# Unread fp32 products on TensorE ahead of the waits of block 2

### Which function is being tuned?

```python
def hybrid_mixer(x, w_in, ...):
    proj = x @ w_in
    gm_u, gm_v, q, k, v, g, a_lr = jnp.split(proj, [...], axis=-1)
    gm_u, gm_v = gelu(gm_u), gelu(gm_v)
    out_a = chunked_spatial_gating(gm_u, gm_v, gm_ws, gm_bs, gm_ln_g, gm_ln_b)
    log_a = log_sigmoid(a_lr @ gla_wa2 + gla_ba) / GLA_TAU
    o = gla_chunked(q, k, v, log_a)              # recurrent state over chunks of 64 tokens
    o = o * rsqrt(mean(square(o)) + RMS_EPS) * gla_norm_g
    out_b = o * silu(g)
    return jnp.concatenate([out_a, out_b], axis=-1) @ w_out

def second_block(x, ...):
    for layer in range(2):
        h = hybrid_mixer(x, ...)
        x = layer_norm(DEEPNORM_ALPHA * x + h, ln_mix_g[layer], ln_mix_b[layer])
        if layer == 0:
            f = swiglu(x, ffn_w_gate, ffn_w_up, ffn_w_down)      # width 2816
        else:
            f = moe_swiglu(x, router_w, e_gate, e_up, e_down)    # 8 experts, top 2, width 3584
        x = layer_norm(DEEPNORM_ALPHA * x + f, ln_ffn_g[layer], ln_ffn_b[layer])
    return x
```

### Which lines change?

A helper issues n products of the identity with the first 512 columns of the constants, plain fp32, into a PSUM bank that nobody reads before it is written anew. It waits for nothing and raises nothing. It is called in both layers of block 2: six at the start of the layer, two ahead of the wait for the states, four after the first half of y has been turned and ahead of the wait for its split, and six after the product with w_out.

```diff
--- before.py
+++ after.py
@@ -1942,9 +1942,15 @@
                 product(h_hi, h_lo, FF1 // P, 2, 20, before=before)
 
 
+            def keep_clock(n, b):
+
+                for _ in range(n):
+                    pe.matmul(b[:, :], ident, const[:, 0:512], start=True, stop=True)
+
             me.enter(1, 0)
             for layer in range(DEPTH):
                 g0, c0 = (0, 25)[layer], (0, 20)[layer]
+                keep_clock(6, bank[6])
                 before = turn_rows(x, normalised)
                 before[0, 6] = lambda: small_gates(g0)
 
@@ -1991,6 +1997,7 @@
                         op = pe.matmul(bank[tt][:, h * P:(h + 1) * P], ws_t[:, h, :], vn[:, tt, h * P:(h + 1) * P],
                                        start=True, stop=True)
                 op.then_inc(*me.up(s.spatial_full))
+                keep_clock(2, bank[5])
                 pe.wait_ge(*me.next(s.states_made))
                 for tt in range(TT):
                     for h in range(GH):
@@ -2003,7 +2010,10 @@
                         for i, (a, b) in enumerate(parts):
                             op = pe.matmul(bank[2 + tt][:, h * P:(h + 1) * P], a, b, start=i == 0, stop=i == len(parts) - 1)
                 op.then_inc(*me.up(s.lin_full))
-                product(x_hi, x_lo, KT, 2, g0 + 6, before=turn_rows(y, normalised))
+                before = turn_rows(y, normalised)
+                before[0, 0] = lambda: keep_clock(4, bank[6])
+                product(x_hi, x_lo, KT, 2, g0 + 6, before=before)
+                keep_clock(6, bank[6])
                 before = turn_rows(x, normalised)
                 if layer == 0:
                     def after_pair(c):
```

### What did one profiled run look like?

One profiled execution on the slowest core, in us unless ns is written; L12 is line 12 of the kernel. 1 busy time (PEld: TensorE's weight loads), 2 busy tenths in 40 slices (PEclk: granted clock), 3 DMA queues, 4 the chain that ended last, 5 costly groups with the idle time before them and its releaser, 6 DMA issues.

```text
span 2263.0 us, 26478 instructions
## 1 busy us (share of the span) xinstructions
PE 2130.9 (94%) x9880; PEld 1748.4 (77%) x9880; DVE 1621.9 (72%) x1546; ACT 1202.3 (53%) x1009; POOL 75.1 (3%) x78
## 2 busy tenths in 40 slices
PE   8989999988999897999887999999999999999996
PEld 6777887767788676888675887888787888888785
DVE  5865553676664476455485888888888888979897
ACT  5324442433453243344342766767676767767674
POOL 0300000030100101000100000000000000000000
PEclk9999999999999998999997999999999999999998
DMA  6304454430545344555334989889898979899894
GB/s 238 123 33 151 172 184 165 149 112 26 200 173 191 141 150 138 193 184 188 130 112 152 369 302 392 346 352 370 322 369 316 380 303 390 324 370 369 325 370 168
DMA packets 75034, 534.20 MB, mean 236 GB/s; under 512 B 8512, under 2 KB 8672, under 8 KB 10832
## 3 DMA queue, kind: packets, MB, share of 16 engines
q1 hardware_dynamic: 72688, 525.43, 61.3%
q0 software_dynamic: 2272, 7.76, 1.0%
HBM read 532.11 MB, written 1.05 MB: 236 GB/s over the span
## 4 chain that ended last, share of the span: by engine, by line
PE 86%; DVE 10%; ACT 3%; issue 1%; DMA 0%; DVEq 0%; SPq 0%; ACTq 0%
PE bank L2068 13%; PE bank L2070 13%; PE bank L2069 13%; PE bank L1663 12%; PE bank L1664 11%; PE bank L1665 11%; DVE w_lo L908 2%; PE bank L1682 2%; PE bank L1704 2%; ACT w_hi L629 1%; PE bank L2101 1%; PE bank L1691 1%; DVE conv L1334 1%; PE bank L1913 1%; PE bank L1891 1%
## 5 line engine op out<-in xcount | busy, mean ns | idle before, releaser
L908 DVE TENSOR_TENSOR w_lo<-raw,w_hi 128x2048 fp32r<-128x2048 f32 x499 | 1125.3, 2297 | 245.0 <-ACT w_hi L629 239.7
L629 ACT ACTIVATE w_hi<-raw 128x2048 fp32r<-128x2048 f32 x499 | 924.5, 1909 | 110.9 <-PE bank L1665 102.7
L1663 PE MATMUL bank<-w_hi,x_hi 128*128 128x512 f32 x944 | 381.6, 404 | 33.9 <-DVE x_lo L946 15.4
L1664 PE MATMUL bank<-w_hi,x_lo 128*128 128x512 f32 x944 | 374.9, 397 | 0.0
L1665 PE MATMUL bank<-w_lo,x_hi 128*128 128x512 f32 x944 | 374.9, 397 | 0.0
L2068 PE MATMUL bank<-w_hi,xe_hi 128*128 128x512 f32 x896 | 353.5, 395 | 0.5 <-DVE w_lo L908 0.5
L2070 PE MATMUL bank<-w_lo,xe_hi 128*128 128x512 f32 x896 | 349.5, 390 | 0.0
L2069 PE MATMUL bank<-w_hi,xe_lo 128*128 128x512 f32 x896 | 348.9, 389 | 0.0
L1663 PEld LDWEIGHTS bank<-w_hi,x_hi 128*128 128x128 f32 x944 | 182.4, 193 | 75.7 <-issue 32.3
L1665 PEld LDWEIGHTS bank<-w_lo,x_hi 128*128 128x128 f32 x944 | 181.5, 192 | 39.4
L1664 PEld LDWEIGHTS bank<-w_hi,x_lo 128*128 128x128 f32 x944 | 182.1, 193 | 36.1
(11 more groups left out here) (303 smaller groups left out, 1838.1 us busy)
## 6 DMA issues: line engine op xcount, KB each, us to landing
raw<-in_weights SPq DMA_DIRECT2D x499, 1024.0 KB, 4.8
const<-in_const POOLq DMA_DIRECT2D x1, 1028.0 KB, 6.8
x<-in_x SPq DMA_DIRECT2D x2, 512.0 KB, 5.1
gb<-in_ln_mix_g POOLq DMA_DIRECT2D x2, 512.0 KB, 4.0
gb<-in_ln_mix_b POOLq DMA_DIRECT2D x2, 512.0 KB, 5.2
gb<-in_ln_ffn_g POOLq DMA_DIRECT2D x2, 512.0 KB, 4.2
gb<-in_ln_ffn_b POOLq DMA_DIRECT2D x2, 512.0 KB, 5.4
out_x<-x SPq DMA_DIRECT2D x1, 1024.0 KB, 3.9
```

Source lines behind the costliest of these rows:

```text
L629: act.activation(w_hi[splits.slot(body, k)][:, :], raw[slot][:, :], ACT.Copy).then_inc(*me.up(s.hi_made))
L908: dve.tensor_tensor(w_lo[slot][:, :], raw[slot][:, :], w_hi[high][:, :].bitcast(F32), ALU.subtract)\
L1663: pe.matmul(out, hi[:, kt, rows], w_hi[high][:, cols], start=kt == 0, stop=False)
L1664: pe.matmul(out, lo[:, kt, rows], w_hi[high][:, cols], start=False, stop=False)
```

### How long did it take before?

| what | value |
|---|---|
| median of 3 runs | 2266.33 us |
| profiled execution, its own time | 2264.77 us |
| its span in the trace | 2263.0 us |
| granted TensorE clock, mean | 0.972 |
| TensorE busy | 2130.9 us (94%) |
| VectorE busy | 1621.9 us (72%) |
| ScalarE busy | 1202.3 us (53%) |
| chain that ended last | PE 86%, DVE 10%, ACT 3% |
| starts of successive 128x512 split products, in full stride | 0.23 us apart |
| the same just after the norm at 1088 us | 0.43 us apart |

### What was expected?

TensorE was taken to bound block 2, except in waits for VectorE, with half clock during or after them. Norms 11.4, layer 1 states 3.1 and y 0.2 a layer: about 15 us, cut to 10, for 2256 us (2249 to 2263).

### Faster or slower?

About level: a run takes 0.27% less time than it did.

The changed kernel takes 2262.06 us (median of 14 runs, 2258.15 to 2264.14), the kernel before 2266.98 us (14 runs, 2264.88 to 2270.97): a ratio of 0.9973, with a 95% interval of 0.9966 to 0.9981. That is 6.1 us faster (0.0027 of 2267; the interval is 4.3 to 7.7 us). The two medians are 4.9 us apart, as single executions of either kernel spread by 6 us.

A forecast was written before the change was run, and what follows sets the result against it.

The forecast's parts named there:

- That the clock is what is won: Block 2, after TensorE's idle waits: what can be saved is the restart at half clock, about 15 us in sum.
- That each addition is shorter than its wait: Added 5.2 us ahead of full norms, 1.7 ahead of states, 3.4 ahead of x_lo; waits 6.84, 3.13, 4.28 us.
- The forecast that it would outlast the waits, for 2285 us: Clock falls anyway; half-clock additions outlast waits by 3.5 us at four norms, 2.5 at y; slower given 0.03.
- The state products of layer 1, put at 3.1 us: Layer 1's 40 state instructions would take 4.35 us, not 7.52, saving 3.1; those of layer 0 save nothing.
- Two groups of turned rows on the path behind each norm, at 0.85 us each: After a norm, two groups of eight transposing instructions are on the path, each saving 0.85 us at full clock.
- Six products behind each norm, 1.2 us: After a norm, six products of a slab are on the path, each saving 0.2 us.
- the fourth norm's 3 us: At the fourth norm, where the small router products follow, about 3 us would be saved.
- The term for the four norms: About 2.8 us saved at each of three norms and about 3 at the fourth: 11.4 us.
- the discount: Gaps of 1 to 2 us and VectorE take part of the gain: two thirds of about 15 counted, 10 us.
- 0.2 us a layer around y: Around y only 0.2 us a layer is saved, as the next wait is for VectorE itself.

### Why was the prediction right on the side and too high in size?

The main cause: with the added products in two waits (ahead of the states of layer 1 and of the split of y in layer 0) the granted clock was 1.00 through each wait, where its mean had been 0.84 and 0.89, and the long work of TensorE behind each no longer starts at half clock. In layer 1 the state products took 4.75 us instead of 7.52, and from them to the norm 42.20 us instead of 45.00. In layer 0 the first part of w_out ran at full clock (mean granted clock 1.00 instead of 0.78 from 855 to 875 us), and from y to the norm it took 28.38 us instead of 30.87. Each is borne out in eight profiled kernels. The state products of layer 1 ran at full clock (1.00) in the four that have the two full-width products ahead of them; in the other four it was 0.50 to 0.52 on average over their first 6 us, and 1.00 over the last 1.3. From y to the norm of layer 0 it took 28.4 to 30.0 us in the four kernels with the four full-width products at y (granted clock 1.00 over the first 5 us in three, 0.66 in the one of 30.0 us), and 30.9 us in the other four (0.50). These 5.3 us are most of the 6.8 us that block 2 lost in the profile. The timed runs give 6.1 us, a ratio of 0.9973 (0.9966 to 0.9981).

- **That the clock is what is won: right.** With every call kept but each product 8 columns wide, the clock was at 0.50 behind the norm of layer 1 and the ratio was 0.9999. In the state products of layer 1 it was 1.00 behind two products of full width, and 0.51 for the first 6 us behind two narrow ones.
- **That each addition is shorter than its wait: right.** In layer 1, 1.69, 1.39 and 0.64 us of idle time were left of 6.84, 3.13 and 4.28 us, and no added product is in the chain that ended last. The forecast that it would outlast the waits, for 2285 us, did not come about.
- **The state products of layer 1, put at 3.1 us: right.** 2.8 us were measured, in the whole change and with the two products alone (42.21 us), and nothing in layer 0, where they had been at full clock before. That last point was read from a window, 838 to 844 us, that ends before these products start at 844.82 us. It holds all the same: from 844 to 850 us the granted clock was 1.00.
- **Two groups of turned rows on the path behind each norm, at 0.85 us each: wrong.** In layer 1 the first group did run at full clock (1.00), 1.09 us instead of 1.97, but the next product started 3.57 us after it instead of 3.58. VectorE does the second half of the norm before it splits the first half of the turned rows, so the turn has slack: a turn shorter by 0.88 us moved the next product by 0.01 us. In layer 1 of the kernel before, that half kept it busy from 1087.91 to 1090.69 us, and only then came the split that the product at 1091.63 us waited for. The second group stayed at half clock (0.50, and 1.91 us both times).
- **Six products behind each norm, 1.2 us: mis-sized.** The clock fell again between the turned rows and their split (mean 0.58 in the gap of 3.24 us at the norm ahead of layer 0), or just behind that gap, when two or three of the six products had run (1.00 in the gaps of 2.48 us of the next two norms, 0.50 from about 1 us into the products behind them). The norm ahead of layer 0 gained nothing, the one behind its w_out 0.8 us and the one ahead of layer 1 0.6 us; with the calls of six taken out, 0.4 and 0.2 us of these were still gained. The router's products, counted into the fourth norm's 3 us, started 0.21 us apart at a granted clock of 0.50 before and after and gained 0.1 us. The term for the four norms was 11.4 us ahead of the discount (1.7 and 1.2 us at a norm, which make 2.9 and not the 2.8 it was put at). Measured, the calls of six alone made a ratio of 0.9996 and no gain in block 2; beside the others they added 0.4 us, no more than one part with the same code differs by between two kernels (0.6 us). With two products more in that gap at three norms, the clock was 1.00 there, and the ratio was 0.9962.
- **0.2 us a layer around y: wrong, on the low side.** It was put so low because VectorE ends the next wait, of 1.05 us, between the split of y and its second turn. From that turn on w_out runs without a wait, and in layer 0 the first 5 us of this were still at half clock (0.50 from 858.66 to 863.66 us). That was worth 2.5 us there, and nothing in layer 1, where the clock had come back already (1.00 from 1181.95 to 1190 us). The four products ahead of y alone shortened block 2 by 3.3 us.

So 15 us were summed and cut to 10 for falls of the clock and for VectorE, and about 6 came. The time, 2262.06 us, lies in the range of 2249 to 2263, near its end. That is partly luck: a term that was far too high met one that was all but left out, and only the state products were sized right.

### What carries over to other kernels?

Here half clock cost something where TensorE's own work set the next step (2.8 us at the state products of layer 1, 2.5 us at w_out of layer 0), and 0.01 us where VectorE did (the first turned rows of layer 1). So mark the stretches at 0.50 in the windows, and count just the part of each that is unbroken TensorE work on the path. The products nobody reads delayed nothing in waits that they ended before (0.64 to 1.69 us were left in layer 1), and they paid ahead of the long unbroken work of TensorE (the state products, w_out). Look at the gaps between the wait and that work as well: a filled 6.84 us wait brought nothing (ratio 0.9996) while a gap of 2.5 us behind it stayed open, and filling the gaps at three norms too made the stretch 3.2 us shorter.

### What did the runs show that was not expected?

- The length of a wait alone did not decide what clock the work behind it got here. Ahead of the state products TensorE was idle for 3.12 and 3.13 us in the two layers before the change; the products then ran at 1.00 in layer 0, and at 0.50 for the first 5.7 us in layer 1. With only the two products at the states kept, the clock fell in the 4.3 us wait ahead of the split of y in both layers (mean 0.90 and 0.93 over the wait, 0.50 and 0.51 behind it), where the products behind it start 0.43 us apart. By the second turn of y it was back in layer 1 (1.09 us) and not in layer 0 (1.97 us). With the two products more behind the norms, the clock fell behind y of layer 1 (0.57 from 1177 to 1181 us), with waits of 0.64 and 2.50 us; in the changed kernel it was 1.00 there with waits of 0.64 and 2.49 us. What decides it was not settled.
- One profile's untouched first block ends up to 6.4 us later than another's: the first turned rows of block 2 started at 766.80 us in the kernel before and at 773.17 us in the kernel with the two products at the states alone. That is as much as the whole effect, so stretches inside the trace told the variants apart better than the times did.
